# AdaLN units 30 to 43 of a two-layer DiT step moved off TensorE into the first MLP

### Which function is being tuned?

```python
def ada_mods(cvec, w_ada, b_ada):
    m = jax.nn.silu(cvec) @ w_ada + b_ada
    return jnp.split(m[:, None, :], 6, axis=-1)

def sq_relu_mlp(h, w1, w2):
    return jnp.square(jax.nn.relu(h @ w1)) @ w2

for li in range(DEPTH):                      # DEPTH = 2, D_MODEL = 1024, D_FF = 4096
    sh1, sc1, g1, sh2, sc2, g2 = ada_mods(c, p['w_ada'][li], p['b_ada'][li])
    h = rms_norm(x, p['norm_w'][li, 0]) * (1 + sc1) + sh1
    ...                                      # even layer: HGRN2 + sliding window; odd layer: differential attention
    x = x + g1 * y
    h = rms_norm(x, p['norm_w'][li, 1]) * (1 + sc2) + sh2
    x = x + g2 * sq_relu_mlp(h, p['w_mlp1'][li], p['w_mlp2'][li])
```

### Which lines change?

AdaLN units 30 to 43 leave the stream of weight units. Each is loaded into one of four buffers `adaw` of its own. In 14 of the first MLP's units (v = 3 to 6, 11 to 14, 19 to 22, 27, 28) VectorE sums four k tiles for the first condition, ScalarE multiplies the other four tiles for the first and all eight for the second condition (12 activations of 128x256), GpSimd adds, and TensorE turns the four 128x128 blocks of sums three units later, in the middle of the unit. The relu squares `relu2` of the first MLP go from GpSimd to ScalarE.

```diff
+LATE = list(range(30, 44))
+LATE_AT = [v for v in range(32) if v % 8 in (3, 4, 5, 6)][:12] + [27, 28]
+SLOTS = 4
+DVE_K = 4
...
-    return [2 * u + 4, 2 * u + 5] + ([30 + u - 9] if u >= 9 else [])
+    return [a for a in (2 * u + 4, 2 * u + 5) if a < LATE[0]]
...
-MLP_ADAS = {20: 36, 23: 37, 26: 38, 29: 39, 32: 40, 35: 41, 38: 42, 41: 43}
...   (ada30 to ada35 and adt30 to adt35 leave the job lists of the even layer)
@@ sync @@
+            def load_late(n):
+                if n == 0:
+                    sp.wait_ge(gemm_done, 14)
+                    sp.wait_ge(out_dma, 16 * 3)
+                if n >= SLOTS:
+                    sp.wait_ge(ada_summed, n - SLOTS + 1)
+                a = LATE[n]
+                sp.dma_start(adaw[:, n % SLOTS, :, :], unit_cols(t["w_ada"][a // ADA_COLS], (a % ADA_COLS) * UC)
+                             ).then_inc(adaw_in[n % SLOTS], 16)
...
+                v = STREAM[pos][1] - U_MLP0
+                load(mlp_unit(0, v % 8, v // 8), pos)
+                if v - 2 in LATE_AT:
+                    load_late(LATE_AT.index(v - 2))
@@ tensor @@
+            def late_turn(n):
+                pe.wait_ge(ada_summed, n + 1)
+                take("tb", f"ada{LATE[n]}")
+                for c in range(2):
+                    for i in range(2):
+                        b = P * (2 * c + i)
+                        mm = turn(TB[:, b:b + P], late_sums(n)[:, c, P * i:P * i + P])
+                mm.then_inc(tb_full, 1)
...
-                        if base + i in MLP_ADAS:
-                            a = MLP_ADAS[base + i]
-                            middle = {1: lambda: ada_turn(a)} if half else {2: lambda: ada_mm(a)}
+                        v = base + i - U_MLP0
+                        if half and v - 3 in LATE_AT:
+                            middle = {0: lambda n=LATE_AT.index(v - 3): late_turn(n)}
@@ scalar @@
+            def late_products(n):
+                slot = n % SLOTS
+                act.wait_ge(adaw_in[slot], 16 * (n // SLOTS + 1))
+                if n:
+                    act.wait_ge(prod_used, n)
+                for k in range(DVE_K, KT):
+                    act.activation(adaprod[:, k - DVE_K, :], adaw[:, slot, k, :], ACT.Copy, scale=cst[:, k, 0:1])
+                for k in list(range(DVE_K, KT)) + list(range(DVE_K)):
+                    if k == 0:
+                        act.wait_ge(ada_begun, n + 1)
+                    ins = act.activation(adaw[:, slot, k, :], adaw[:, slot, k, :], ACT.Copy, scale=cst[:, k, 1:2])
+                ins.then_inc(ada_scaled, 1)
...
+                        if u < U_ODD:
+                            if i >= 2:
+                                act.wait_ge(hid_set, n_hid + i - 1)
+                            act.activation(relu2[:, u % 2, :], r, ACT.Square).then_inc(relu2_set, 1)
                         act.activation(hidH[:, 2 * i:2 * i + 2, :].rearrange("p a b -> p (a b)"), r,
                                        ACT.Square).then_inc(relu_sq, 1)
                     if i < ends:
                         split_high(u + 2, POS["u", u + 2], g)
-                    if u + 1 in MLP_ADAS:
-                        ada_copy(MLP_ADAS[u + 1])
+                    if u - U_MLP0 in LATE_AT:
+                        late_products(LATE_AT.index(u - U_MLP0))
@@ vector @@
+            def late_begin(n):
+                if n >= 4:
+                    dve.wait_ge(tb_full, TB_USE[f"ada{LATE[n - 4]}"] + 1)
+                dve.wait_ge(adaw_in[n % SLOTS], 16 * (n // SLOTS + 1))
+                acc = late_sums(n)[:, 0, :]
+                settle(dve.tensor_scalar(acc, adaw[:, n % SLOTS, 0, :], cst[:, 0, 0:1], None, ALU.mult))
+                for k in range(1, DVE_K):
+                    ins = dve.scalar_tensor_tensor(acc, adaw[:, n % SLOTS, k, :], cst[:, k, 0:1], acc, ALU.mult, ALU.add)
+                    if k < DVE_K - 1:
+                        settle(ins)
+                ins.then_inc(ada_begun, 1)
+            def late_mods(n):
...               (waits for the turned sums, reduces them, adds the bias into mods)
                     if i < ends:
                         split_low(u + 2, g)
-                    if u + 1 in MLP_ADAS:
-                        ada(MLP_ADAS[u + 1])
+                    if u - U_MLP0 in LATE_AT:
+                        late_begin(LATE_AT.index(u - U_MLP0))
+                    if u - U_MLP0 - 2 in LATE_AT:
+                        late_mods(LATE_AT.index(u - U_MLP0 - 2))
@@ gpsimd @@
-            with pool.Fori(0, 4) as g:
-                relu_squares(U_MLP0, g, 0)
+            def late_sum(n):
+                w, low = adaw[:, n % SLOTS, :, :], late_sums(n)
+                pool.wait_ge(ada_scaled, n + 1)
+                settle(pool.tensor_tensor(adaprod[:, 0:2, :], adaprod[:, 0:2, :], adaprod[:, 2:4, :], ALU.add))
+                settle(pool.tensor_tensor(adaprod[:, 0, :], adaprod[:, 0, :], adaprod[:, 1, :], ALU.add))
+                pool.tensor_tensor(low[:, 0, :], low[:, 0, :], adaprod[:, 0, :], ALU.add).then_inc(prod_used, 1)
+                for half in (4, 2):
+                    settle(pool.tensor_tensor(w[:, 0:half, :], w[:, 0:half, :], w[:, half:2 * half, :], ALU.add))
+                pool.wait_ge(prod_used, n + 1)
+                if n >= 4:
+                    pool.wait_ge(tb_full, TB_USE[f"ada{LATE[n - 4]}"] + 1)
+                pool.tensor_tensor(low[:, 1, :], w[:, 0, :], w[:, 1, :], ALU.add).then_inc(ada_summed, 1)
+            for n in range(len(LATE)):
+                late_sum(n)
```

More of the change, by code:

```diff
@@ L70 @@
 ADA_FIRST = [4, 0, 5, 1, 6, 2, 7, 3]
-TAIL_ADAS = [34, 35]
+LATE = list(range(30, 44))
+LATE_AT = [v for v in range(32) if v % 8 in (3, 4, 5, 6)][:12] + [27, 28]
+SLOTS = 4
+DVE_K = 4
 def adas_of(u):
@@ L83 @@
     STREAM += [("a", _a) for _a in adas_of(_u)] + [("u", _u + 2)]
-STREAM += [("a", _a) for _a in TAIL_ADAS]
-MLP_ADAS = {20: 36, 23: 37, 26: 38, 29: 39, 32: 40, 35: 41, 38: 42, 41: 43}
 for _u in range(15, U_ODD + 2):
-    STREAM += [("u", _u)] + ([("a", MLP_ADAS[_u - 1])] if _u - 1 in MLP_ADAS else [])
+    STREAM += [("u", _u)]
 ODD_ADAS = {2: [44, 45, 46, 47]}
@@ L121 @@
 EVEN_PE = """
[L122 to L131, removed]
+    u2.03 ada8 u2.44 adt8 ada9 u2.56 adt9 u2.77 u3.04 ada10 u3.56 adt10 ada11 tq0 u3.77 adt11 u4.00 tq1 u4.11 ada12 tk
@@ new lines @@
+    u4.25 adt12 u4.66 ada13 sc0 u4.77 u5.01 adt13 sc1 u5.23 ada14 u5.45 adt14 u5.67 u6.01 ada15 tpa0 u6.25 hg0 adt15
+    u6.67 hg2 ada16 u7.00 tpb0 sc2 u7.11 adt16 ada17 u7.23 adt17 pv0 hg4 tpa1 u7.47 hg6 ada18 u8.01 adt18 u8.22 hg8
+    ada19 tpb1 sc3 u8.33 adt19 u8.47 hg10 pv1 tpa2 u9.01 tpb2 sc4 pv2 tpa3 u9.23 tpb3 u9.44 sc5 u9.56 pv3 tpa4 u9.77
+    hg12 u10.04 hg14 tpb4 ada20 u10.55 adt20 ada21 u10.67 hg1 adt21 ada22 sc6 adt22 ada23 pv4 adt23 hg3 tpa5 tpb5 sc7
+    pv5 tpa6 tpb6 ada24 sc8 adt24 pv6 u11.01 ada25 hg5 u11.22 adt25 u11.33 tile0 turned0 u11.44 hg7 u11.56 u11.77 hg9
@@ L132 @@
+    hgO0 tpa7 ada26 tpb7 sc9 pv7 adt26 u12.00 ada27 tpa8 hg11 u12.11 tpb8 sc10 pv8 tpa9 u12.22 hgO1 tpb9 sc11 u12.34
+    pv9 u12.55 adt27 tpa10 hg13 tpb10 state0 u12.67 ada28 hg15 adt28 pv10 tpa11 ada29 tpb11 tile1 turned1 pv11 adt29
+    state1 hgN0 u14.02 hgO2 hgN1 u14.33 hgO3 hgN2 u13.01 hgN3 u13.23 u13.46 u13.77 u14.47 u15.07 u16.07
 """.split()
 EVEN_ACT = """
-    sp2.0 ev0 sp2.1 ev1 sp3 rs0 ada8 ada9 rs1 sp4 ev2 rs2 ada10 ada11 tq0 ev3 sp5 tq1 eb3 ada12 tk ada13 ex0 sp6 ev4 es0 eb4
-    ada14 ex1 es1 ev5 ada15 tpa0 sp7 mix2 ev6 eb6 ada16 tpb0 mix4 ex2 ada17 es2 sp8 tpa1 pv0 mix6 ev7 eb7 ada18 mix8
@@ L138 @@
[L138 to L142, removed]
+    sp2.0 ev0 sp2.1 ev1 sp3 rs0 ada8 ada9 rs1 sp4 ev2 rs2 ada10 ada11 tq0 ev3 sp5 tq1 eb3 ada12 tk ada13 ex0 sp6 ev4
@@ new lines @@
+    es0 eb4 ada14 ex1 es1 ev5 ada15 tpa0 sp7 mix2 ev6 eb6 ada16 tpb0 mix4 ex2 ada17 es2 sp8 tpa1 pv0 mix6 ev7 eb7
+    ada18 mix8 ada19 tpb1 mix10 sp9 ex3 es3 ev8 tpa2 pv1 tpb2 mix12 pv2 tpa3 ex4 tpb3 es4 sp10 ex5 ev9 pv3 tpa4 es5
+    mix14 tpb4 ada20 ada21 mix3 ada22 ada23 ex6 es6 pv4 tpa5 tpb5 mix5 sp11 tpa6 pv5 ex7 tpb6 es7 ada24 pv6 ex8 es8
+    ada25 mix7 tile0 turned0 sp12 mix9 ev11 ev10 hgO0 tpa7 mix11 ada26 tpb7 pv7 ex9 es9 ada27 tpa8 tpb8 mix13 pv8 ex10
+    tpa9 es10 sp13 hgO1 tpb9 pv9 ex11 es11 tpa10 tpb10 state0 mix15 ev12 ada28 pv10 tpa11 sp14 tpb11 ada29 tile1
@@ L143 @@
+    turned1 pv11 swo0 swo1 swo2 state1 hgN0 swo3 hgH0 hgO2 hgN1 hgO3 hgH1 hgN2 hgH2 hgN3 hgH3
 """.split()
 EVEN_DVE = """
[L147 to L150, removed]
@@ L151 @@
-    adt31 grow9 ev10 mx9 adt26 share9 hg11 grow11 mx10 share10 sp13 mx11 adt27 share11 hg13 grow13 adt32 hg15 adt28
-    ins1 grow15 sp14 adt29 swo0 swo1 swo2 hgN0 swo3 gate0 hgH0 hgN1 gate1 hgH1 hgN2 gate2 hgH2 hgN3 gate3 adt33 hgH3
-    adt34 adt35
+    sp2.0 ev0 sp2.1 sp3 rs0 ev1 adt8 rs1 adt9 sp4 ev2 rs2 adt10 adt11 sp5 ev3 adt12 masks mx0 adt13 sp6 share0 mx1 ev4
+    share1 adt14 ev5 hf0 ks0 sp7 hg0 adt15 hg2 grow2 ev6 mx2 adt16 share2 adt17 hg4 grow4 sp8 hg6 grow6 ev7 adt18 hg8
```

(33 more changed lines are left out.)

### Where does the old version spend its time?

One profiled execution on the slowest core, in us unless ns is written; L12 is line 12 of the kernel. 1 busy time (PEld: TensorE's weight loads), 2 busy tenths in 40 slices (PEclk: granted clock), 3 DMA queues, 4 the chain that ended last, 5 costly groups with the idle time before them and its releaser, 6 DMA issues.

```text
span 1047.8 us, 17863 instructions
## 1 busy us (share of the span) xinstructions
PE 1020.6 (97%) x7330; PEld 941.7 (90%) x7330; DVE 568.5 (54%) x914; ACT 486.1 (46%) x858; POOL 140.8 (13%) x173
## 2 busy tenths in 40 slices
PE   6999999999999999999999999999999999999997
PEld 3888885778999999999997989886999999999997
DVE  5556676564744345354457576576465445345452
ACT  5544665664553342342344556667464234252342
POOL 0162200011010010110110342350001011010110
PEclk9999999999999999999999999998999999999999
DMA  9987719645435445445445532223223524333311
GB/s 330 343 283 244 237 48 322 202 162 195 152 121 167 155 161 161 161 159 162 153 129 186 176 104 68 86 87 101 80 81 121 162 92 149 120 120 120 121 41 61
DMA packets 156974, 160.44 MB, mean 153 GB/s; under 512 B 3146, under 2 KB 155108, under 8 KB 156900
## 3 DMA queue, kind: packets, MB, share of 16 engines
q1 hardware_dynamic: 154512, 156.15, 45.0%
q0 software_dynamic: 704, 1.97, 0.6%
q10 hardware_dynamic: 1684, 1.26, 0.4%
HBM read 156.09 MB, written 3.28 MB: 152 GB/s over the span
## 4 chain that ended last, share of the span: by engine, by line
PE 92%; DVE 3%; ACT 2%; issue 1%; DMA 1%; SPq 0%; DVEq 0%; ACTq 0%
PE G L585 63%; PE G L590 13%; PE OB L607 4%; PE TB L554 4%; PE SC L918 2%; PE OB L932 1%; PE SC L694 1%; DMA raw<-in_w_ada 1%; PE OB L715 1%; PE OB L785 1%; PE TB L900 1%; ACT wH L1024 1%; PE SC L670 1%; PE SC L664 1%; PE SC L626 1%
## 5 line engine op out<-in xcount | busy, mean ns | idle before, releaser
L585 PE MATMUL G<-opH,wH 128*128 128x386 f32 (+1 forms) x768 | 267.7, 349 | 1.1 <-DVE wL L1505 0.8
L1024 ACT ACTIVATE wH<-raw 128x2048 fp32r<-128x2048 f32 x94 | 179.6, 1911 | 180.9 <-PE G L585 178.1
L585 PE MATMUL G<-opH,wL 128*128 128x386 f32 (+1 forms) x768 | 260.4, 339 | 0.0
L585 PE MATMUL G<-opL,wH 128*128 128x386 f32 (+1 forms) x768 | 260.2, 339 | 0.0
L1505 DVE TENSOR_TENSOR wL<-raw,wH 128x2048 fp32r<-128x2048 f32 x94 | 215.8, 2296 | 42.9 <-ACT wH L1024 42.9
L585 PE MATMUL G<-hidH,wH 128*128 128x384 f32 x512 | 173.3, 338 | 0.0
L585 PE MATMUL G<-hidH,wL 128*128 128x384 f32 x512 | 172.1, 336 | 0.0
L585 PE MATMUL G<-hidL,wH 128*128 128x384 f32 x512 | 172.1, 336 | 0.0
L585 PEld LDWEIGHTS G<-opH,wH 128*128 128x128 f32 x768 | 144.9, 189 | 9.8 <-issue 5.4
L585 PEld LDWEIGHTS G<-opL,wH 128*128 128x128 f32 x768 | 144.8, 189 | 1.6
L585 PEld LDWEIGHTS G<-opH,wL 128*128 128x128 f32 x768 | 144.9, 189 | 0.0
(11 more groups left out here) (246 smaller groups left out, 1192.6 us busy)
## 6 DMA issues: line engine op xcount, KB each, us to landing
raw<-in_w_mlp SPq DMA_DIRECT2D x64, 1024.0 KB, 5.2
raw<-in_w_ada SPq DMA_DIRECT2D x48, 1024.0 KB, 7.0
raw<-in_w_in_even SPq DMA_DIRECT2D x13, 1024.0 KB, 7.2
raw<-in_w_in_odd SPq DMA_DIRECT2D x12, 1024.0 KB, 5.1
raw<-in_w_out_even SPq DMA_DIRECT2D x4, 1024.0 KB, 6.6
raw<-in_w_out_odd SPq DMA_DIRECT2D x4, 1024.0 KB, 5.0
xin<-in_x_sample SPq DMA_DIRECT2D x2, 512.0 KB, 5.7
out_y_sample<-yout SPq DMA_DIRECT2D x1, 768.0 KB, 4.1
```

Source lines behind the costliest of these rows:

```text
L585: mm = pe.matmul(G[:, s, 512 * m:512 * m + cols], w[:, s, k, P * m:P * m + P], a[:, k, 0:cols], start=first and q == 0, stop=last and q == 2)
L1024: act.activation(wH[:, u % 2, :, :], raw[:, pos % RAW, :, :], ACT.Copy).then_inc(w_high, 1)
```

### How long did it take before?

| what | value |
|---|---|
| time, median of 3 | 1047.94 us |
| the profiled execution: its span | 1047.8 us |
| TensorE busy in the span | 1020.6 us (97%) |
| VectorE / ScalarE / GpSimd busy | 568.5 / 486.1 / 140.8 us |
| chain of waits, share by engine | PE 92%, DVE 3%, ACT 2%, issue 1%, DMA 1% |
| chain, AdaLN matmuls (PE OB L607) | 4% |
| first MLP, 281 to 548 us: TensorE / VectorE / ScalarE busy | 266.63 / 125.62 / 101.64 us of 267.00 |
| the same stretch: granted TensorE clock, DMA share | 1.00, 0.46 |
| 150 to 200 us and 200 to 250 us: TensorE busy | 46.62 and 48.55 us of 50.00 |
| `wH<-raw` on ScalarE, `wL<-raw` on VectorE, mean of one | 1911 ns, 2296 ns |
| `hidL` subtraction on VectorE, `relu` scaling on VectorE (first MLP) | 959 ns, 948 ns |

### Did it help?

The edit cost 2.8% of the run time.

The kernel became slower: 1078.87 us median (1075.59 to 1082.38, 4 runs) against 1048.01 us (1047.23 to 1048.32, 4 runs), a ratio of 1.0285 with a 95% interval of 1.0263 to 1.0308. The profiled execution spans 1077.1 us.

A forecast was written before the change was run, and what follows sets the result against it. The prediction took TensorE to bound the kernel where the change acts. It summed 3.7 (first MLP) + 6 (even layer) - 1 (late starts) = 8.7 us saved, about 1039 us, and forecast 1038.5 us, between 1034.5 and 1043.

The forecast's parts named there:

- 3.7 us less work: First MLP: eight AdaLN units at 1.42 us leave TensorE, 14 turns at 0.55 us stay, saving 3.7 us.
- TensorE's cost of an AdaLN unit: First MLP: an AdaLN unit costs TensorE 1.42 us before; after, only a four-block turn with its switch, 0.55 us.
- 6 us from the even layer: Even layer: six AdaLN units go, 8.5 us, of which some returns as waits, so 6 us saved.
- The loop of 8.1 us beside a unit of 8.32: Late units: high part 1.9, low part 2.3, sums 1.9, last products 2.0 us, together 8.1, fit beside TensorE's 8.32.
- GpSimd's additions ... are 5.4 us a unit and off the path: Late units: GpSimd's additions, 2816 values each at 1.9 ns, take 5.4 us a unit and delay nothing.
- the term of 1.9 us for the four sums: Late units: VectorE's four sums take about 0.48 us each, 1.9 us of the loop.
- The 1 us for starting late: Each group's first late unit: the relu chain comes first, delaying the third unit after by 0.3 to 0.6 us, three times.
- stands in for: First MLP: the square on ScalarE (0.85 us) replaces GpSimd's 1.47, leaving the chain to `hidL` about as long.
- The way to slower that the prediction named: Late units: the ScalarE and VectorE loop overruns; 14 units wait 1.2 us each, 17 us, about 1055 us; slower 0.06.

The follow-up runs named there:

- the six later kernels: The six experiments, each with one alteration to the changed kernel; measured from 1041.16 us (GpSimd's additions nearly left out) to 1070.06 us (relu squares back on GpSimd).

### Why was the prediction wrong?

The kernel took 1078.87 us where 1038.5 was forecast and 1048.0 was the time before.

The main cause: VectorE and GpSimd shut each other out. In the late units (those that carry AdaLN work) GpSimd's additions run at the same time as VectorE's operations with both operands in SBUF, and each such operation that starts behind an addition stands until the addition is over. VectorE's four sums took 5.7 us in place of 1.9. They are in the loop high part, low part, sums, last products, next high part, so this loop took 11.7 us where TensorE needs 8.3 us for a unit, and TensorE waited 27 us for low parts, where it had waited 0.8. With GpSimd's additions nearly left out the loop took 7.9 us and the kernel 1041.2 us, inside the range that was forecast (1034.5 to 1043). With everything computed but VectorE's running sum kept in PSUM, so that each operation has one SBUF operand, the sums took 2.0 us beside the same additions and the kernel 1058.6 us. So of the 37.7 us between 1078.9 and 1041.2, the shutting out of the sums accounts for 20.3; some 5 us of them are shorter busy time of TensorE at a higher granted clock. The other 17.4 are also GpSimd's doing, but are not divided further. The place of the sums in the loop is as much a part of the cause as the hold: with everything computed and the sums only put ahead of the low part, the kernel took 1052.4 us, though its sums (4.0 us in one unit, 5.3 in the next) and its low parts (4.5 and 3.4 us) were still held up.

From the end of the even layer to the end of the first MLP the kernel took 36.7 us more. TensorE was idle for 30.3 us there, against 0.4, and busy for 6.8 us more. The second part the prediction did not have: the granted clock of TensorE fell below 1.00 in three places, each right behind a wait, for a loss of about 7 us (an estimate from the granted clocks, 0.83, 0.83 and 0.66, each over 10 us). As TensorE had some 3.7 us less work by the terms below, another 3.7 us of busy time are not explained.

The Trainium skill, "SBUF — State Buffer", section "Who interferes with whom", states that a VectorE instruction with two SBUF inputs contends with a GpSimd instruction that reads SBUF and that the second to start fully blocks, while one with a single SBUF input does not contend outside the two-port modes. The traces agree: three sums ended 0.3 us behind three additions, an addition of 0.74 us took 2.67 behind the subtraction, and with one operand in PSUM a sum took 0.48 us beside an addition. They agree also that the order of starting decides: as changed the low part started first and an addition of 256 columns stood behind it, and with VectorE's sums put ahead of the low part, the addition of 1024 columns started first and the low part took 4.48 us in place of 2.29.

Point by point:

- TensorE's cost of an AdaLN unit, 1.42 us before and 0.55 us after: right. With the additions nearly out, a group of eight units with four turns took 69.63 us; before, one with three AdaLN units took 71.64, so 71.64 - 3 x 1.42 = 67.38 without any, and a turn costs (69.63 - 67.38) / 4 = 0.56 us. The first MLP came out 2.7 us shorter there, against 3.7 less 1 forecast; that the two agree is in part luck, since the 1 us was meant for late units, where TensorE did not wait at all in that run, and its one wait for a low part (1.1 us) lies ahead of them.
- 6 us from the even layer: right in size. It was 6.7 us in the profiled execution. The profiled executions of the six later kernels, whose even layer is the same, ended it 3.0 to 7.9 us earlier than before.
- The loop of 8.1 us beside a unit of 8.32: its terms hold when GpSimd is still (7.9 us). The step that failed is "GpSimd's additions ... are 5.4 us a unit and off the path", and with it the term of 1.9 us for the four sums, which measured 5.7. ScalarE does wait 3.2 us a unit until GpSimd frees its product buffer, but its last four products then wait 1.6 us more for VectorE's sums, so as changed GpSimd acts on the loop through the operations of VectorE that it holds up. The additions themselves are 7.3 us a unit rather than 5.4: they took 2.4 to 2.9 ns a column, not the 1.9 ns of the 768-column squares.
- The 1 us for starting late stood for a loop that nearly fits; TensorE waited 25.4 us for low parts from 300 to 590 us. Besides, the terms of the sum give 1047.9 - 8.7 = 1039.2 us, and the 0.7 us from there to 1038.5 has no term.
- That the relu square on ScalarE "stands in for" GpSimd's: right for the chain to `hidL` (4.06 and 4.19 us), wrong as a whole. The high part stands behind both squares on ScalarE, so the low part comes 0.7 us later. That costs nothing while TensorE has a lead, and each group begins without one after its late units. With the squares back on GpSimd the kernel took 1070.1 us, 8.8 us less. TensorE's waits for low parts were 4.5 us shorter there; the larger part of the difference, 5.8 us, is shorter busy time of TensorE, with the clock low in one place and not three. That the square causes this part too is not shown.
- The way to slower that the prediction named, a loop that does not fit in a unit, is the one that came, but it was priced at 1.2 us for each of 14 units without a reason for it. The loop exceeded a unit by 3.4 us in all late units but the first of a group.

What stays open: how the remaining 17.4 us divide between the single product buffer, GpSimd's own pace and the other operations that are held up. With the sum in PSUM and two product buffers TensorE's wait for low parts was 1.1 us in the MLP, but its turns then waited 9.8 us for GpSimd's sums, and the kernel took 1054.6 us, still slower than before (ratio 1.0053, at least 1.0037). Late units spread apart, so that GpSimd can catch up, and the PSUM sum together with the turned order were not tried.

### What carries over to other kernels?

Before moving work to GpSimd because it is idle, list what VectorE does in the same stretch: an operation with two SBUF operands can stand for the whole length of a GpSimd operation, so the price is paid on VectorE's chain, and long additions are the worst neighbours. Keeping one operand in PSUM took the hold off the sums here (5.7 to 2.0 us), with a bank that lay free. Changing the order so that the held sums stood ahead of the low part, and no longer between it and ScalarE's last products, helped somewhat more (1052.4 us against 1058.6). And check a chain to each of its ends: a second square on ScalarE left `hidL` alone and delayed the high part that stands behind it.

### What was not expected of the hardware?

- The hold is by whole instructions and goes both ways: a 0.48 us operation took 2.53 us, a 0.74 us addition 2.67 us, a 2.29 us subtraction 4.48 us. The addition of 4 columns into `mods` at L1606 took 2.32 us instead of 0.16 beside the large addition:

```profile
361.93 2.32 DVE L1606 TENSOR_TENSOR mods<-small,vecs 128x4 f32<-128x4 f32 x1
```

- A `tensor_scalar` from SBUF to SBUF, with one operand, was held up as well (0.82 us against 0.34), but not when it wrote to PSUM (0.47 us). No run shows why.
- The granted clock of TensorE, 1.00 before throughout the MLP, was 0.93 in 325 to 340 us, 0.95 in 340 to 355 and 0.89 in 445 to 460, stretches in which TensorE waited for part of the time; in 415 to 430 us, with as much waiting, it stayed at 1.00. It fell behind waits of 2.23, 1.97 and 3.24 us (ending at 338.02, 452.83 and 580.94) and not behind waits of 2.24 and 2.25 us (ending at 418.28 and 499.64). From 581 to 587 us it was 0.50, the lower of its two levels (1.2 GHz): 30 matmuls took 8.31 us there, as long as a whole unit of 48 before. When it falls is open.

```profile
580.94 8.31 PE G L608 x30
```
